# Attention steps reordered so that the two heads of a query tile stand side by side, with their value products issued together

## The chip, the cores and the metric

The kernel runs on one core of one Trainium2 chip. The metric is the device time of one execution in microseconds (us).

## The reference

One layer of a hybrid encoder over 512 prompt tokens and 64 sample tokens, width 2048. A combined projection gives queries, keys and values. Eight pairs of heads attend in a sliding window with a learned sink ("swa"), eight pairs with a forgetting bias over all earlier positions ("fox"); then come the output projection, a feed-forward part with squared ReLU, layer norms and a gate. Cut to the attention:

```python
def sink_attention(q, k, v, mask, sinks):
    s = jnp.einsum("bnqhgd,bnkhd->bnhgqk", q, k, preferred_element_type=jnp.float32) * ATTN_SCALE
    ...
    e = jnp.exp(s - m)
    p = e / (jnp.sum(e, axis=-1, keepdims=True) + jnp.exp(sink - m))
    return jnp.einsum("bnhgqk,bnkhd->bnqhgd", p.astype(v.dtype), v)

def fox_attention(q, k, v, f_q, f_k, pos_q, pos_k):
    s = jnp.einsum("bqhd,bkhd->bhqk", q, k, preferred_element_type=jnp.float32) * ATTN_SCALE
    s = s + jnp.swapaxes(f_q, 1, 2)[..., :, None] - jnp.swapaxes(f_k, 1, 2)[..., None, :]
    s = jnp.where(pos_k[None, :] <= pos_q[:, None], s, -jnp.inf)
    p = jax.nn.softmax(s, axis=-1)
    return jnp.einsum("bhqk,bkhd->bqhd", p.astype(v.dtype), v)
```

## The kernel before

All matmuls of weights and activations are split into a high and a low part, so a projection tile of 128 output features over 576 tokens takes 16 blocks (c = 0 to 15), each of six TensorE matmuls over 288 columns (`products`, line 621). The attention has no stage of its own: its small operations are threaded between the blocks of the projection tiles. `swa_between` calls one attention slot per block (`SWA_SLOTS`, line 106: from block 15 of one tile on, then blocks 0 to 13 of the next), `fox_between` one slot for every three blocks (`FOX_SLOTS`, line 112), and the last fox pair has a table of its own (`LAST_SLOTS`, line 129).

A pair of heads has ten steps (`STEPS`): two heads times four prompt query tiles of 128 rows (qt = 0 to 3) and one sample query tile (qt = 4). `step_of` (line 218) says which step is which head and tile. Each engine writes out the same slots in program order in its own `attend`. In slot j

- PE computes the scores of step j into one of two PSUM banks (lines 858, 859, the mask in 863), transposes the normalised rows of step j-3 (893, 896) into the single PSUM tile `turn_ps`, and multiplies step j-4's transposed rows with the values (913) into `out_ps`;
- DVE takes the row maximum of step j (1694) and normalises step j-1 (1699, 1702);
- ACT takes the exponential of step j (1153) and copies the transposed rows of step j-3 out of `turn_ps` into one of the two buffers of `pt` (the copy helper, line 1089).

The order is held by semaphores: a transposition waits until the copy of the step before it has left `turn_ps` (`turn_out`), a copy waits until the value product that read its `pt` buffer two steps earlier is done (`weighed`), and the exponential of step j stands ahead of the copy of step j-3 on ACT. A head has 64 features, so a value product has a 64-column weight tile; head 0 writes PSUM partitions 0 to 63 of `out_ps`, head 1 partitions 64 to 127. These are the two column tiles of the array. A float32 matmul of this kind is two rows in the trace, each a weight load (PEld) and a matmul (PE).

```python
def step_of(s):
    return (s // 4, s % 4) if s < 8 else (s - 8, 4)
```

So a pair runs head 0's four prompt tiles, then head 1's four, then the two sample tiles.

Of the kernel before, what the change touches and what calls it, by code (L numbers as in the profile page):

```python
# [12 lines left out]
PROMPT, SAMPLE = 512, 64  # L13
# [119 lines left out]
def lin(const, i, step):  # L133

    return const if i is None else i * step + const
# [81 lines left out]

def step_of(s):

    return (s // 4, s % 4) if s < 8 else (s - 8, 4)  # L220

def span(kind, j):

    head, qt = step_of(j)
    if kind == "swa":
        keys = 128 if qt == 0 else 256 if qt < 4 else WIN + SAMPLE
        return 512 * (j % 2) + (SINK_A if head == 0 else SINK_B - keys), 1 + keys
    return (512 * (j % 2), 128 * (qt + 1)) if qt < 4 else (0, PAST + SAMPLE)  # L230
# [8 lines left out]
def build(nc, t):  # L239
# [5 lines left out]
    with outer:  # L245
# [3 lines left out]
        def sem(name):  # L249
            return outer.enter_context(nc.semaphore(name))  # L250
# [80 lines left out]
        fox = ExitStack()  # L331
# [54 lines left out]
        scores_ps, turn_ps, out_ps = misc[:, 0:1024], misc[:, 1024:1536], misc[:, 1536:2048]  # L386
# [25 lines left out]
        def tile_ps(n):  # L412
            return misc_halves(IN_MISC[n]) if n in IN_MISC else tiles_ps[n % 2][:, :, 0:HALF]
# [41 lines left out]
        weighed = sem("weighed")  # L455
# [47 lines left out]
        def settle(eng):  # L503

            eng.sem_inc(settled, 1)
# [109 lines left out]
        def _(pe):  # L615
            def products(dst, hi, lo, xh, xl, first, last, begin=False, parts=(0, 1)):

                ins = None
                for a, (w, x) in enumerate(((hi, xh), (hi, xl), (lo, xh))):
                    for h in parts:  # L620
                        ins = nc.tensor.matmul(dst[:, h, :], w, x[:, h * HALF:(h + 1) * HALF],  # L621
                                               start=first and a == 0, stop=last and a == 2)
                        if begin and a == 0 and h == parts[0]:
                            ins.then_inc(units_begun, 1)
                return ins
# [213 lines left out]
            def attend(kind, j, pair, i=None, dp=0):  # L839

                g0, dg = STEPS * pair, STEPS * dp
                q1, k1, k2 = (sq1, sk1, sk2) if kind == "swa" else (fq1, fk1, fk2)
                p, pt = (s_p, s_pt) if kind == "swa" else (f_p, f_pt)
                if j < STEPS:
                    head, qt = step_of(j)
                    if j == 0:
                        pe.wait_ge(out_free, lin(2 * pair + 1, i, 2 * dp))
                        if kind == "swa":
                            pe.wait_ge(sinks_set, lin(pair + 1, i, dp))
                    both = kind == "fox" and qt == 4  # L850
                    pe.wait_ge(exp_done, lin(g0 + j + (2 if both else 1), i, dg))
                    lhs = slice(128 * qt, 128 * qt + 128) if qt < 4 else slice(TOK - 128, TOK)
                    ins = None

                    def score(at, width, ka, kb, key, mask=None):
                        dst = scores_ps[:, at:at + width]
                        qb = q1 if kind == "swa" else fq2
                        nc.tensor.matmul(dst, q1[:, head, lhs], ka[:, head, key:key + width], start=True, stop=False)  # L858
                        last = nc.tensor.matmul(dst, qb[:, head, lhs], kb[:, head, key:key + width], start=False,  # L859
                                                stop=mask is None)  # L860
                        if mask is not None:
                            m, mw = mask
                            last = nc.tensor.matmul(scores_ps[:, at + width - mw:at + width], ident_r[:, :], m,  # L863
                                                    start=False, stop=True)
                        return last
                    at = 512 * (j % 2)
                    if kind == "swa":
                        at = span(kind, j)[0] + (1 if head == 0 else 0)
                        if qt == 0:
                            ins = score(at, 128, k1, k2, 0, (win_r[:, 128:256], 128))  # L870
                        elif qt < 4:
                            ins = score(at, 256, k1, k2, 128 * (qt - 1), (win_r[:, :], 256))
                        else:
                            score(at, 128, k1, k2, CACHE_COL)
                            ins = score(at + WIN, SAMPLE, k1, k2, PROMPT)
                    else:
                        if qt < 4:
                            ins = score(at, 128 * (qt + 1), k1, k2, 0, (tri_r[:, :], 128))
                        else:
                            score(0, PAST, fc1, fc2, 0)  # L880
                            ins = score(512, SAMPLE, k1, k2, PROMPT, (tri_r[:, 64:128], SAMPLE))
                    ins.then_inc(scored, 1)
                if 3 <= j <= STEPS + 2:
                    s = j - 3
                    head, qt = step_of(s)
                    pe.wait_ge(normed, lin(g0 + s + 1, i, dg))
                    pe.wait_ge(turn_out, lin(g0 + s + 1, i, dg))
                    if qt == 4 and i is not None:
                        settle(pe)
                    cols_ = key_cols(kind, qt, head)  # L890
                    for k, col in enumerate(cols_):
                        if qt < 4:
                            ins = nc.tensor.transpose(turn_ps[:, 128 * k:128 * k + 128], p[:, s % 4, col:col + 128], ident[:, :])  # L893
                        else:
                            keys = SAMPLE if k == len(cols_) - 1 else 128
                            ins = nc.tensor.transpose(turn_ps[0:keys, 64 * k:64 * k + 64], p[64:128, s % 4, col:col + keys],
                                                      ident[64:128, 64:128])
                    ins.then_inc(turned, 1)
                if j >= 4:
                    s = j - 4  # L900
                    head, qt = step_of(s)
                    pe.wait_ge(turn_out, lin(g0 + s + 2, i, dg))
                    if s == 8:
                        pe.wait_ge(exp_done, lin(g0 + STEPS + 2, i, dg))
                    if s == 8 and kind == "fox":
                        pe.wait_ge(cv_landed, lin(16 * (pair - PAIRS) + 16, i, 16 * dp))
                    width = 128 if qt < 4 else SAMPLE
                    dst = out_ps[64 * head:64 * head + 64, 128 * qt:128 * qt + 128] if qt < 4 else \
                        scores_ps[64 * head:64 * head + 64, 512 - SAMPLE:512]
                    vals = value_tiles(kind, qt)  # L910
                    for k, (vt, at) in enumerate(vals):
                        keys = SAMPLE if qt == 4 and k == len(vals) - 1 else 128
                        ins = nc.tensor.matmul(dst, vt[0:keys, at, 64 * head:64 * head + 64],  # L913
                                               pt[0:keys, s % 2, width * k:width * k + width],
                                               start=k == 0, stop=k == len(vals) - 1)
                    ins.then_inc(weighed, 1)

            def key_cols(kind, qt, head):

                if kind == "swa":  # L920
                    first = 1 - head
                    return [first] if qt == 0 else [first, first + 128]
                return [128 * k for k in range(qt + 1)]

            def value_tiles(kind, qt):
                if kind == "swa":
                    return [(sv, 0)] if qt == 0 else [(sv, qt - 1), (sv, qt)] if qt < 4 else [(sv, 5), (sv, 4)]
                return [(fv, k) for k in range(qt + 1)] if qt < 4 else [(c_v, k) for k in range(4)] + [(fv, 4)]
# [27 lines left out]
            def swa_rest(c, pair, i=None, dp=0):  # L956

                if SWA_SLOTS.get(KT + c, SLOTS) < SLOTS:
                    attend("swa", SWA_SLOTS[KT + c], pair, i, dp)
# [101 lines left out]
            for u in range(4):  # L1061
                slot = ring_slot(U_PE + u)
                pe.wait_ge(w_split, RING + U_PE + u + 1)
                for j in range(4):
# [3 lines left out]
                    for k in range(2):  # L1068
                        cut = slice(512 * k + 128 * j, 512 * k + 128 * j + 128)
                        ins = products(tile_ps(n), w_hi[:, slot, cut], w_lo[:, slot, cut], p_hi[:, k, :], p_lo[:, k, :],  # L1070
                                       k == 0, k == 1, begin=j == 0 and k == 0)
# [1496 lines left out]
```

## Time and profile before

| | |
|---|---|
| device time, median of 3 runs | 2665.02 us (2662.77 to 2668.62) |
| profiled execution, span from first to last instruction | 2666.2 us |
| PE busy | 2619.3 us, 98% of the span |
| DVE, ACT, POOL busy | 67%, 42%, 8% |
| TensorE clock granted, mean | 0.991 |
| swa and fox attention | from 108.85 us to about 768 us, between projection matmuls |

The profiled execution's own time is its span, 2666.2 us, within the three runs and 1.2 us over their median. In the rows below, a time is the start in us from the start of the span; "0.42" behind it is how long the row lasted, and "x2" says that two instructions of the same kind stand in one row. Matmuls are pipelined: a row's duration runs past the start of the next matmul, so the cost of one is read from start to start.

### The profile page before, as it was taken

What the parts mean: (1) busy time and instruction counts of PE and PEld (TensorE: products, weight loads), DVE (VectorE), ACT (ScalarE), POOL (GpSimd) and SP (SyncE); (2) the same over time, 40 slices, a digit from 0 to 9 for tenths busy, and PEclk for the clock granted to TensorE, in tenths of its full rate; (3) what the DMA queues carried; (4) which work ended last, traced back from release to release, by engine and by line L of the source; (5) the groups of instructions that cost most, each with busy time, mean ns of one, the idle gap of its engine ahead of it and who ended that gap; (6) DMA issues with size and microseconds to landing.
All of it is one profiled execution on the core that took longest, in us unless ns stands there. A gap on an engine that the chain in (4) does not pass through costs nothing.

```text
span 2666.2 us, 48019 instructions
## 1 busy us (share of the span) xinstructions
PE 2619.3 (98%) x19425; PEld 2547.6 (96%) x19425; DVE 1793.2 (67%) x2364; ACT 1128.6 (42%) x1666; POOL 218.5 (8%) x321
## 2 busy tenths in 40 slices
PE   6999999999999999999999999999999999999998
PEld 6888899999989999999999999999999999999998
DVE  6876534343543488888888888878888888887532
ACT  4544434343522255555555555433333333334421
POOL 0100111121200000000000000210000000000000
PEclk8999999999999989999999999999999999999999
DMA  5311222222232234555555555995566456323231
GB/s 168 122 55 32 76 85 80 78 79 74 93 112 80 81 125 157 214 189 188 189 189 188 188 189 178 331 362 164 166 218 219 138 177 219 105 64 99 98 107 54
DMA packets 222459, 381.80 MB, mean 143 GB/s; under 512 B 17712, under 2 KB 153648, under 8 KB 220336
## 3 DMA queue, kind: packets, MB, share of 16 engines
q1 hardware_dynamic: 181936, 211.40, 25.3%
q0 software_dynamic: 38992, 166.42, 16.8%
q8 instruction: 154, 2.52, 0.4%
q10 hardware_dynamic: 1328, 1.05, 0.1%
q14 instruction: 49, 0.40, 0.0%
HBM read 293.14 MB, written 85.66 MB: 142 GB/s over the span
## 4 chain that ended last, share of the span: by engine, by line
PE 90%; DVE 5%; issue 1%; DMA 1%; ACT 1%; SPq 1%; ACTq 0%; POOL 0%; DVEq 0%
PE tile L700 34%; PE tile L621 31%; PE misc L700 14%; PE misc L913 4%; PE misc L621 2%; PE misc L893 1%; PE misc L859 1%; PE misc L858 1%; DVE w_lo L1574 1%; DVE acc L1664 1%; DMA raw<-in_w 1%; DVE acc L1662 1%; SPq L587 1%; DVE x_lo L1671 0%; PE misc L863 0%
## 5 line engine op out<-in xcount | busy, mean ns | idle before, releaser
L1089 ACT ACTIVATE o_hi<-raw 128x1024 fp32r<-128x1024 f32 x427 | 451.9, 1060 | 686.1 <-PE tile L700 232.5
L2041 DVE TENSOR_TENSOR o_lo<-raw,o_hi 128x1024 fp32r<-128x1024 f32 x427 | 522.2, 1223 | 178.8 <-ACT o_hi L1089 177.6
L621 PE MATMUL tile<-x_hi,w_hi 128*128 128x288 f32 (+1 forms) x2144 | 490.2, 306 | 6.7 <-ACT pe_c L1089 3.0
L621 PE MATMUL tile<-x_hi,w_lo 128*128 128x288 f32 (+1 forms) x2144 | 469.8, 297 | 0.0
L621 PE MATMUL tile<-x_lo,w_hi 128*128 128x288 f32 (+1 forms) x2144 | 468.8, 297 | 0.0
L700 PE MATMUL misc<-dop,o_hi 128*128 128x288 f32 x2048 | 412.9, 296 | 1.9 <-DVE acc L2099 1.8
L621 PEld LDWEIGHTS tile<-x_hi,w_hi 128*128 128x128 f32 (+1 forms) x2144 | 342.7, 188 | 33.5 <-issue 25.4
L700 PE MATMUL tile<-t_r,o_hi 128*128 128x288 f32 x1856 | 370.2, 295 | 0.6 <-DVE c_two L2079 0.6
L621 PEld LDWEIGHTS tile<-x_hi,w_lo 128*128 128x128 f32 (+1 forms) x2144 | 347.2, 188 | 1.4
L621 PEld LDWEIGHTS tile<-x_lo,w_hi 128*128 128x128 f32 (+1 forms) x2144 | 347.0, 188 | 1.4
L700 PEld LDWEIGHTS misc<-dop,o_hi 128*128 128x128 f32 x2048 | 328.2, 188 | 3.5 <-issue 3.5
L700 PE MATMUL tile<-dop,o_hi 128*128 128x288 f32 x1536 | 310.0, 296 | 0.0
L700 PE MATMUL misc<-dop,o_lo 128*128 128x288 f32 x1024 | 301.1, 294 | 0.0
L700 PEld LDWEIGHTS tile<-t_r,o_hi 128*128 128x128 f32 x1856 | 297.0, 188 | 0.8 <-issue 0.8
L1574 DVE TENSOR_TENSOR w_lo<-w_raw,w_hi 128x1024 fp32r<-128x1024 f32 x150 | 181.3, 1223 | 153.5 <-ACT w_hi L1089 153.4
L700 PE MATMUL tile<-t_r,o_lo 128*128 128x288 f32 x928 | 272.5, 294 | 0.0
L700 PEld LDWEIGHTS tile<-dop,o_hi 128*128 128x128 f32 x1536 | 246.3, 188 | 0.1
L700 PE MATMUL tile<-dop,o_lo 128*128 128x288 f32 x768 | 225.8, 294 | 0.0
L700 PE MATMUL tile<-x_hi,o_lo 128*128 128x288 f32 x696 | 204.9, 294 | 0.0
L700 PE MATMUL tile<-x_lo,o_hi 128*128 128x288 f32 x696 | 204.9, 294 | 0.0
L700 PE MATMUL tile<-x_hi,o_hi 128*128 128x288 f32 x696 | 204.8, 294 | 0.0
L700 PEld LDWEIGHTS misc<-dop,o_lo 128*128 128x128 f32 x1024 | 192.9, 188 | 0.0
(278 smaller groups left out, 3800.6 us busy)
## 6 DMA issues: line engine op xcount, KB each, us to landing
w_raw<-in_w SPq DMA_DIRECT2D x150, 512.0 KB, 3.7
raw<-in_w SPq DMA_DIRECT2D x512, 128.0 KB, 2.9
dop<-hid_operands POOLq DMA_DIRECT2D x56, 1152.0 KB, 8.3
raw<-in_w SPq DMA_DIRECT2D x116, 512.0 KB, 4.6
hid_operands<-x_hi POOLq DMA_DIRECT2D x29, 1008.0 KB, 5.0
hid_operands<-x_lo POOLq DMA_DIRECT2D x29, 1008.0 KB, 6.8
h_rows<-acc POOLq DMA_DIRECT2D x8, 1152.0 KB, 5.6
acc<-h_rows POOLq DMA_DIRECT2D x6, 1152.0 KB, 8.0
```

Of the source, the lines that this page charges most:

```text
L587: sp.dma_start(dst_[:, r, b], src_[:, :, par, row, :]).then_inc(raw_landed[n % 2][q], 16)
L621: ins = nc.tensor.matmul(dst[:, h, :], w, x[:, h * HALF:(h + 1) * HALF], start=first and a == 0, stop=last and a == 2)
L700: ins = nc.tensor.matmul(dst, w, b, start=first and a == 0, stop=last and a == 2, skip_group_check=True)
L858: nc.tensor.matmul(dst, q1[:, head, lhs], ka[:, head, key:key + width], start=True, stop=False)
L859: last = nc.tensor.matmul(dst, qb[:, head, lhs], kb[:, head, key:key + width], start=False, stop=mask is None)
L893: ins = nc.tensor.transpose(turn_ps[:, 128 * k:128 * k + 128], p[:, s % 4, col:col + 128], ident[:, :])
L913: ins = nc.tensor.matmul(dst, vt[0:keys, at, 64 * head:64 * head + 64], pt[0:keys, s % 2, width * k:width * k + width], start=k == 0, stop ...
L1089: return nc.scalar.activation(out, in_, func, scale=scale)
L1574: V.tensor_tensor(w_lo[:, ring_slot(u), :], w_raw[:, ring_slot(u), :], w_hi[:, ring_slot(u), :], ALU.subtract)\
L1662: chain.add(V.tensor_tensor(acc[:, c, at], acc[:, c, at], MEANS[L][:, at], ALU.subtract))
L1664: V.tensor_tensor(acc[:, c, at], acc[:, c, at], ROOTS[L][:, at], ALU.mult).then_inc(half_mul if half else ln_mul, 1)
L2041: V.tensor_tensor(o_lo[g % 3][:, :], raw[n % 2][SOURCE[s]][:, :], o_hi[g % 3][:, :], ALU.subtract)\
```

## The change

`step_of` now alternates the heads: step s is head s % 2 of query tile s // 2. On PE the value products are issued only in odd slots from 5 to 13, for both heads of a query tile at once, key block by key block, head 0 then head 1. The even steps use `pt` buffer 0 and the odd ones buffer 1, as before. The other engines' code is untouched, but follows `step_of`.

```diff
 def step_of(s):
-    return (s // 4, s % 4) if s < 8 else (s - 8, 4)
+    return (s % 2, s // 2)
...
-                if j >= 4:
+                if j >= 5 and j % 2 == 1:
                     s = j - 4
-                    head, qt = step_of(s)
+                    qt = step_of(s)[1]
                     pe.wait_ge(turn_out, lin(g0 + s + 2, i, dg))
-                    if s == 8:
+                    if qt == 4:
                         pe.wait_ge(exp_done, lin(g0 + STEPS + 2, i, dg))
-                    if s == 8 and kind == "fox":
+                    if qt == 4 and kind == "fox":
                         pe.wait_ge(cv_landed, lin(16 * (pair - PAIRS) + 16, i, 16 * dp))
...
                     for k, (vt, at) in enumerate(vals):
                         keys = SAMPLE if qt == 4 and k == len(vals) - 1 else 128
-                        ins = nc.tensor.matmul(dst, vt[0:keys, at, 64 * head:64 * head + 64],
-                                               pt[0:keys, s % 2, width * k:width * k + width],
-                                               start=k == 0, stop=k == len(vals) - 1)
-                    ins.then_inc(weighed, 1)
+                        for head in range(2):
+                            rows = slice(64 * head, 64 * head + 64)
+                            ins = nc.tensor.matmul(dst[rows], vt[0:keys, at, rows],
+                                                   pt[0:keys, head, width * k:width * k + width],
+                                                   start=k == 0, stop=k == len(vals) - 1)
+                            if k == len(vals) - 1:
+                                ins.then_inc(weighed, 1)
```

PE in the first swa pair, slots 5 to 7, as the difference of the two orders. Scores are L858 to L863, transpositions L893, value products L913 (before) and L914 (changed), each counted as the program has it, one for two rows of the trace; L621 is the projection block between slots.

```order
 L863 MATMUL misc<-win_r,ident_r 128x256
 L893 MATMUL misc<-ident_r,s_p 128x128 x2
-L913 MATMUL misc<-s_pt,sv 64x128 x2
+L914 MATMUL misc<-s_pt,sv 64x128 x2
...
 L893 MATMUL misc<-ident_r,s_p 128x128 x2
-L913 MATMUL misc<-s_pt,sv 64x128 x2
...
-L893 MATMUL misc<-ident_r,s_p 128x128
-L913 MATMUL misc<-s_pt,sv 64x128 x2
+L893 MATMUL misc<-ident_r,s_p 128x128 x2
+L914 MATMUL misc<-s_pt,sv 64x128 x4
```

Slot 5 now holds the products of both heads of the first query tile (one key block each). Slot 6 has lost its value products: after its transpositions PE goes straight to the projection block. Slot 7 has both heads of the second tile, two key blocks each.

PE in a fox pair, slots 6 and 7, before; nine rows of L621 (three projection blocks, 18 matmuls) lie between the two slots, of which three are shown.

```order
L863 MATMUL misc<-tri_r,ident_r 128x128
L893 MATMUL misc<-ident_r,f_p 128x128 x4
L913 MATMUL misc<-f_pt,fv 64x128 x3
L621 MATMUL tile<-x_hi,w_hi 128x288 x2
L621 MATMUL tile<-x_lo,w_hi 128x288 x2
L621 MATMUL tile<-x_hi,w_lo 128x288 x2
...
L893 MATMUL misc<-ident_r,f_p 128x128
L913 MATMUL misc<-f_pt,fv 64x128 x4
```

The same two slots of the change:

```order
L893 MATMUL misc<-ident_r,f_p 128x128 x2
L621 MATMUL tile<-x_hi,w_hi 128x288 x2
L621 MATMUL tile<-x_lo,w_hi 128x288 x2
L621 MATMUL tile<-x_hi,w_lo 128x288 x2
...
L893 MATMUL misc<-ident_r,f_p 128x128 x3
L914 MATMUL misc<-f_pt,fv 64x128 x4
```

Before, each of the two slots had a batch of value products of one head. Now slot 6 has none, and slot 7 has the batch of both heads of the second query tile (two key blocks, two heads).

## Rows read from the trace of the kernel before

**Rows 1.** The page: busy time of PE; the chain that ended last, by engine.

```profile
PE 2619.3 (98%) x19425; PEld 2547.6 (96%) x19425; DVE 1793.2 (67%) x2364; ACT 1128.6 (42%) x1666; POOL 218.5 (8%) x321
PE 90%; DVE 5%; issue 1%; DMA 1%; ACT 1%; SPq 1%; ACTq 0%; POOL 0%; DVEq 0%
```

**Rows 2.** Windows: busy time per engine, clock; first 30 us of swa, five swa pairs, 6.5 fox pairs.

```profile
100.00:130.00 30.00, 27.23 (x185) 24.33 (x184) 27.19 (x56) 16.34 (x42) 4.94 (x8) 0.94 0.19 62
164.86:294.54 129.68, 128.70 (x912) 110.72 (x911) 82.97 (x201) 63.28 (x195) 6.81 (x14) 1.00 0.16 47
338.63:700.50 361.87, 361.87 (x2704) 337.62 (x2703) 145.87 (x277) 145.30 (x313) 58.99 (x97) 1.00 0.25 79
```

**Rows 3.** Groups by line and form on PE: value products over 128 columns.

```profile
L913 PE MATMUL misc<-f_pt,fv 128*64 128x128 f32 x320 | 48.6, 283 | 0.0
L913 PE MATMUL misc<-s_pt,sv 128*64 128x128 f32 x224 | 38.2, 287 | 0.0
```

**Rows 4.** Timeline of PE, three fox slots: without value products, with two, with eight.

```profile
403.26 0.27 PE L893 MATMUL misc<-ident_r,f_p 128*128 128x128 f32 x1
...
403.63 0.42 PE L621 MATMUL tile<-x_lo,w_hi 128*128 128x288 f32 x2
...
406.37 0.43 PE L913 MATMUL misc<-f_pt,fv 128*64 128x128 f32 x2
406.73 0.53 PE L621 MATMUL tile<-x_hi,w_hi 128*128 128x288 f32 x2
...
417.78 0.28 PE L893 MATMUL misc<-ident_r,f_p 128*128 128x128 f32 x1
417.99 1.09 PE L913 MATMUL misc<-f_pt,fv 128*64 128x128 f32 x8
419.01 0.53 PE L621 MATMUL tile<-x_hi,w_hi 128*128 128x288 f32 x2
419.38 0.42 PE L621 MATMUL tile<-x_lo,w_hi 128*128 128x288 f32 x2
```

**Rows 5.** Timeline of PE, a fox pair's first sample batch.

```profile
382.30 0.68 PE L913 MATMUL misc<-f_pt,c_v 128*64 128x64 f32 x8
382.91 0.32 PE L913 MATMUL misc<-f_pt,fv 64*64 64x64 f32 x2
383.16 0.54 PE L621 MATMUL tile<-x_hi,w_hi 128*128 128x288 f32 x2
383.53 0.30 PE L621 MATMUL tile<-x_lo,w_hi 128*128 128x288 f32 x1
```

**Rows 6.** Timeline, weight loads (PEld) at the head of the batch of eight.

```profile
417.99 0.13 PEld L913 LDWEIGHTS misc<-f_pt,fv 128*64 128x64 f32 x1
...
418.04 0.25 PEld L913 LDWEIGHTS misc<-f_pt,fv 128*64 128x64 f32 x2
```

**Rows 7.** Timeline of all engines, one swa slot and the next one's mask and transposition.

```profile
174.18 0.28 PE L863 MATMUL misc<-win_r,ident_r 128*128 128x256 f32 x1
...
174.50 0.43 DVE L1694 TENSOR_REDUCE stat<-misc 128x1 f32<-128x257 f32 x1 [0.42 <-PE misc L863]
...
174.62 0.65 PE L913 MATMUL misc<-s_pt,sv 128*64 128x128 f32 x4
...
174.97 0.47 ACT L1153 ACTIVATE s_p<-misc,stat 128x257 f32<-128x257 f32 x1 [1.30 <-DVE stat L1694]
...
175.43 0.37 ACT L1089 ACTIVATE s_pt<-misc 128x256 f32<-128x256 f32 x1
...
176.33 0.29 PE L863 MATMUL misc<-win_r,ident_r 128*128 128x256 f32 x1
...
176.46 0.27 PE L893 MATMUL misc<-ident_r,s_p 128*128 128x128 f32 x1
```

**Rows 8.** Timeline, early slot of the same swa pair where PE does wait for the copy.

```profile
169.79 0.27 ACT L1089 ACTIVATE s_pt<-misc 128x128 f32<-128x128 f32 x1
...
170.20 0.41 PE L893 MATMUL misc<-ident_r,s_p 128*128 128x128 f32 x2 [0.20 <-ACT s_pt L1089]
```

More of the change, by code:

```diff
@@ L898, in attend @@
                     ins.then_inc(turned, 1)
-                if j >= 4:
+                if j >= 5 and j % 2 == 1:
                     s = j - 4
-                    head, qt = step_of(s)
+                    qt = step_of(s)[1]
                     pe.wait_ge(turn_out, lin(g0 + s + 2, i, dg))
-                    if s == 8:
+                    if qt == 4:
                         pe.wait_ge(exp_done, lin(g0 + STEPS + 2, i, dg))
-                    if s == 8 and kind == "fox":
+                    if qt == 4 and kind == "fox":
                         pe.wait_ge(cv_landed, lin(16 * (pair - PAIRS) + 16, i, 16 * dp))
                     width = 128 if qt < 4 else SAMPLE
-                    dst = out_ps[64 * head:64 * head + 64, 128 * qt:128 * qt + 128] if qt < 4 else \
-                        scores_ps[64 * head:64 * head + 64, 512 - SAMPLE:512]
+                    dst = out_ps[:, 128 * qt:128 * qt + 128] if qt < 4 else scores_ps[:, 512 - SAMPLE:512]
                     vals = value_tiles(kind, qt)
```

## The prediction

> **What bounds the kernel now.** The page comes first: PE is busy 98% of the span, and the chain that ended last runs 90% over PE [rows 1]. So what is taken off PE in a stretch comes off the time, unless something else there becomes late. The windows say where that could be: in five swa pairs (129.68 us) PE is busy 128.70 us against 82.97 for DVE and 63.28 for ACT, and in fox PE is busy without a gap, at a granted clock of 1.00 [rows 2]. The weight stream is not near a limit there either: the DMA share is 0.16 and 0.25 [rows 2]. The timelines then show what a slot costs on PE, read from start to start.
>
> **The first term: batches of value products that disappear.** A fox slot without value products takes 0.37 us from its single transposition (403.26) to the third projection matmul (403.63) [rows 4]. The same stretch with eight value products takes 417.78 to 419.38, which is 1.60 us [rows 4]. The matmuls themselves cost 0.11 us each: the batch of two lasts 0.36 us (406.37 to 406.73), the batch of eight 1.02 us (417.99 to 419.01), so six more cost 0.66 [rows 4]. Eight are 0.88, and 1.60 - 0.37 - 0.88 = 0.35 us is left over. That is the price of going from a 128-column weight tile to a 64-column one and back, once per batch, whatever its size.
>
> Before, a pair has ten batches, one per step; afterwards five. The batches of slots 4, 6, 8 and 10 go whole: 4 x 0.35 = 1.40 us per pair. Slot 12 loses the first sample batch, but the 64-row transpositions ahead of it still have to be left for the full array. From 382.30 the before kernel needs 1.23 us to the third projection matmul; ten products of 64 columns at about 0.06 (eight start within 0.61 us) and two projection matmuls (0.26, the 0.37 above less a transposition) leave 0.37 us of switching [rows 5]. Between nothing and 0.37 I take 0.25, since a way out remains. Per pair that is 1.65 us, and for 16 pairs **26.4 us**. The number of products, scores, transpositions, copies and DMAs is the same, and no DMA issue is moved past another.
>
> The Trainium skill (TensorEngine Tiling (Array Packing), Key Properties) says that changing the tiling mode drains the engine while changing the tile alone does not. That the 0.35 us appears once per batch agrees with its first half; no row of the kernel before shows its second half.
>
> **The second term: alternating column tiles.** Within a batch the before kernel stays on one column tile, so no row shows what a change of tile costs or gains. The bounds come from the batch itself. Without any gain, a matmul on the other tile still starts 0.11 us after the one before. At best the tiles run side by side, and each change of tile hides one whole matmul. A batch of both heads with n key blocks has 4n rows (two per matmul, two heads) and 2n - 1 changes. At 128 columns that is 1+3+3+3 = 10 changes in a swa pair and 1+3+5+7 = 16 in a fox pair, 8 x 26 = 208 in all, among the 224 + 320 rows of the trace [rows 3]; 208 x 0.11 = 22.9 us at best. That a change of tile costs something is a rival below. I take a value between, from the weight loads: the second load of a batch starts 0.05 us after the first (417.99, 418.04), when the first matmul can begin, and the third with the second matmul 0.11 us later [rows 6]. If loads keep that order, the load for the other tile starts when the matmul ahead of it starts, and the matmul on that tile can follow 0.05 to 0.06 us later instead of 0.11. That gains 208 x 0.054 = **11.2 us**. The sample products stream 64 columns at about 0.06 us, no more than a load, and gain nothing.
>
> **The third term: a wait that appears in swa.** Slots without products get short, and a transposition must still wait for the copy of the step before. In a swa slot the mask matmul starts at 174.18, the maximum at 174.50, the exponential at 174.97 and the copy at 175.43, ending 175.80 [rows 7]. Where PE did wait, its transposition started 0.14 us after the copy's end (170.06 to 170.20) [rows 8]. So the next transposition cannot start before 175.94, which is 1.76 us after the mask. Today the next mask comes after 2.15 us and the transposition 0.13 later [rows 7]: enough. Without the batch of four (4 x 0.11 + 0.35 = 0.79) the next transposition is due 2.15 - 0.79 + 0.13 = 1.49 us after the mask, so PE idles about 0.27 us. This holds in slots 4, 6 and 8, which still have scores: 3 x 0.27 x 8 pairs = **6.5 us** lost. In the first pairs DVE also does gate work and is busy 27.19 of 30 us [rows 2], as much as PE; I take off another **1.5 us** there (nothing to 3.3, the whole first term of two pairs).
>
> In odd slots ACT's copy now waits for head 0's product of the same slot. The batch starts 0.44 us after the mask (174.18 to 174.62) [rows 7]; the sixth of eight rows starts at most 5 x 0.11 later and lasts 0.27, so the product is done 1.26 us after the mask, when the copy starts anyway (175.43 - 174.18 = 1.25) [rows 7]. In a longer batch it is later, but the slot is longer too. Behind the waiting copy stand the next exponential and weight splits, with ACT busy 63.28 of 129.68 us [rows 2]; if the odd slots were as short as the even ones, this would be one more wait of the third term's size. In fox three projection blocks (18 matmuls, about 2.4 us) lie between slots and cover all of this, so both gains count in full there. The last fox pair has one slot per block of two tiles (12 matmuls) and is counted like the others.
>
> **Sum.** 26.4 + 11.2 - 6.5 - 1.5 = 29.6 us. The profiled execution has a span of 2666.2 us, 1.2 us over the median of 2665.02; taken off the median that gives 2635.4, and I say **2636 us**.
>
> **Rivals.**
> *Full overlap of the column tiles.* For it: the rows of a batch are paced by the matmul (0.11 us), and loads of 0.05 us would fit twice into that. Against it: in the batch no load starts ahead of the matmul before it [rows 6]. Then the second term is 22.9, the sum 41.3, and the time 2624 us. The Trainium skill (TensorEngine Tiling (Array Packing), Key Properties) states that different tiles execute weight loads and matmuls in parallel; by that rule this is the case to expect.
>
> *No overlap.* Both tiles are fed from one stream of matmuls, and the 0.11 us stays. For it: no row shows two matmuls of this kind streaming at once. The sum is 18.4 us and the time 2647 us. The Trainium skill (TensorE: Matmul & The Clock Gate, Part 3, The mechanism) says that a load overlaps a running matmul only when the row group differs, which would put load and matmul in series in both kernels; the trace disagrees, since loads start with the matmul ahead of them and the pace is still 0.11 us [rows 4, 6].
>
> *Slower: every change of tile is paid like a change of mode.* Inside each batch the array would empty at head 0 to head 1 and back. The price is what a change inside a batch costs in the sample batch: eight products take 0.61 us up to the next mode's first row, of which 8 x 0.058 is streaming, so 0.15 us [rows 5]. There are 208 changes plus 80 in the sample batches (2 in a swa pair, 8 in a fox pair), 288 x 0.15 = 43 us; against 18.4 gained the time is 2690 us. It decides from 18.4 / 288 = 0.064 us per change on. Against it: one batch per head shows the empty array only where the column count changes.
>
> *The wait takes over in swa.* If copies lag more than the slot shows (DVE's rotations ahead of the maximum), swa keeps none of its 13.2 us and only fox's half of the first term is left: 2652 us. Against it: DVE is busy 64% and ACT 49% of the five pairs [rows 2].
>
> **Chances.** The forecast 0.42, full overlap 0.22, no overlap 0.20, slower 0.07, the wait takes over 0.06, and 0.03 for something within noise. The range 2620 to 2652 holds the first three and the fourth at its edge, with 4 us under the best case for the 0 to 0.37 of the sample slot; it leaves out 0.1 to 0.15. A measurement of this kernel tells about 0.2% (5 us) from no change: faster by more than that 0.90, within it 0.03, slower 0.07.
>
> **What would show it.** A swa pair should shrink from 129.68 / 5 = 25.9 us by 1.65 + 10 x 0.054 - 0.81 = 1.4, a fox pair from 361.87 / 6.5 = 55.7 by 1.65 + 16 x 0.054 = 2.5. In a batch of the changed kernel, starts 0.11 apart within a head and 0.055 at a change of head mean the forecast; a few ns mean full overlap, 0.11 throughout none, 0.2 or more the slower case. PE should show idle time before the transposition of slots 5, 7 and 9 of swa, released by the copy. A granted clock below 1.00 in these stretches, or PE idle in the slots of fox, would make the whole sum wrong.

## The result, and the profile after

The changed kernel takes 2620.29 us, median of four runs (2618.50 to 2621.29), against 2666.64 us for the kernel before (median of four, 2662.77 to 2668.62). The ratio is 0.982, 95% interval 0.9808 to 0.9832: faster by about 46 us, where 30 were forecast. The time lies at the lower edge of the range; taken as 0.982 of the 2665.02 us that the forecast started from it is 2617 us, below the range. The direction, the first term and the wait in swa came as worked out; the second term was too small by a factor of three, and more was lost to waits than forecast.

| | before | changed |
|---|---|---|
| span of the profiled execution | 2666.2 us | 2619.6 us |
| PE busy | 2619.3 us | 2563.5 us |
| a swa pair, first score to first score | 25.93 us | 23.13 us |
| a fox pair | 55.80 us | 51.64 us |
| last fox pair, first score to last value product | 34.94 us | 34.43 us |

The page of the changed kernel, the lines that answer to [rows 1]:

```profile
PE 2563.5 (98%) x19425; PEld 2510.8 (96%) x19425; DVE 1793.5 (68%) x2364; ACT 1127.3 (43%) x1666; POOL 221.6 (8%) x321
PE 88%; DVE 5%; DMA 2%; SPq 2%; ACT 1%; issue 1%; ACTq 0%; POOL 0%; DVEq 0%; POOLq 0%
```

The same number of PE rows is busy for 55.8 us less, and PE still carries the chain. Now the windows, cut at first scores, of a swa pair, a fox pair, the last fox pair and the first two swa pairs (length, then busy time of PE, PEld, DVE, ACT and POOL, granted clock, DMA share, GB/s). Before:

```profile
190.81:216.74 25.93, 25.73 (x184) 22.14 (x183) 16.68 (x41) 12.71 (x39) 0.00 (x0) 1.00 0.14 41
450.24:506.04 55.80, 55.80 (x419) 52.00 (x418) 22.31 (x42) 22.55 (x48) 9.91 (x16) 1.00 0.25 80
731.64:766.58 34.94, 32.76 (x246) 28.98 (x244) 15.92 (x36) 14.52 (x36) 0.42 (x1) 1.00 0.36 137
108.85:164.86 56.01, 53.63 (x364) 45.91 (x365) 47.05 (x102) 26.25 (x79) 0.00 (x0) 0.97 0.12 39
```

Changed:

```profile
186.47:209.60 23.13, 22.87 (x184) 20.33 (x183) 16.31 (x41) 12.57 (x39) 0.00 (x0) 1.00 0.15 46
424.17:475.81 51.64, 51.53 (x420) 49.13 (x418) 22.50 (x42) 22.54 (x48) 10.05 (x16) 1.00 0.26 85
684.76:719.19 34.43, 30.35 (x246) 27.58 (x244) 15.93 (x36) 14.51 (x36) 0.43 (x1) 0.95 0.36 139
107.32:162.78 55.46, 49.57 (x364) 43.71 (x365) 46.36 (x100) 25.87 (x79) 0.00 (x0) 0.94 0.13 39
```

A steady swa pair gives 2.80 us, a fox pair 4.16. In the other two windows PE is busy for 2.4 and 4.1 us less, yet the windows are only 0.5 us shorter: there PE waits instead. The granted clock there is also lower than before, 0.95 against 1.00 and 0.94 against 0.97, which matters below.

The batch itself, in the timeline of PE of the changed kernel: a slot's last transposition group and a batch of 16 rows, and a sample batch.

```profile
408.41 0.49 PE L896 MATMUL misc<-ident_r,f_p 64*128 64x64 f32 x5
408.83 1.09 PE L914 MATMUL misc<-f_pt,fv 128*64 128x128 f32 x16
409.85 0.53 PE L621 MATMUL tile<-x_hi,w_hi 128*128 128x288 f32 x2
...
415.46 0.69 PE L914 MATMUL misc<-f_pt,c_v 128*64 128x64 f32 x16
416.07 0.33 PE L914 MATMUL misc<-f_pt,fv 64*64 64x64 f32 x4
```

Sixteen rows take 408.83 to 409.85, 1.02 us. Eight rows of one head took exactly that before (417.99 to 419.01 in [rows 4]). The second head costs no time. The sample batch says the same of 64 columns: 16 rows in 0.61 us (415.46 to 416.07), where eight took 0.61 [rows 5].

### The profile page after: what moved, and what is told of

The parts are those of the page before. It is cut to its first block, busy times and chain, and to the rows that moved or that the text cites. A ratio compares the mean times of both kernels' runs of the same rounds, so it can differ in the third digit from the quotient of the medians.

```text
span 2619.6 us, 48019 instructions
## 1 busy us (share of the span) xinstructions
PE 2563.5 (98%) x19425; PEld 2510.8 (96%) x19425; DVE 1793.5 (68%) x2364; ACT 1127.3 (43%) x1666; POOL 221.6 (8%) x321
## 4 chain that ended last, share of the span: by engine, by line
PE 88%; DVE 5%; DMA 2%; SPq 2%; ACT 1%; issue 1%; ACTq 0%; POOL 0%; DVEq 0%; POOLq 0%
PE tile L700 34%; PE tile L621 31%; PE misc L700 14%; PE misc L621 2%; PE misc L914 2%; PE misc L893 1%; SPq L587 1%; DMA raw<-in_w 1%; DVE w_lo L1576 1%; PE misc L859 1%; PE misc L858 1%; DVE acc L1666 1%; DVE acc L1664 1%; DVE x_lo L1673 0%; ACT w_hi L1091 0%
## 5 line engine op out<-in xcount | busy, mean ns | idle before, releaser
L621 PE MATMUL tile<-x_hi,w_hi 128*128 128x288 f32 (+1 forms) x2144 | 490.2, 307 | 6.9 <-ACT pe_c L1091 3.0
L621 PE MATMUL tile<-x_hi,w_lo 128*128 128x288 f32 (+1 forms) x2144 | 470.3, 297 | 0.0
L621 PE MATMUL tile<-x_lo,w_hi 128*128 128x288 f32 (+1 forms) x2144 | 468.9, 297 | 0.0
L621 PEld LDWEIGHTS tile<-x_hi,w_hi 128*128 128x128 f32 (+1 forms) x2144 | 344.2, 189 | 23.2 <-issue 14.6
L621 PEld LDWEIGHTS tile<-x_hi,w_lo 128*128 128x128 f32 (+1 forms) x2144 | 347.8, 189 | 1.3
L621 PEld LDWEIGHTS tile<-x_lo,w_hi 128*128 128x128 f32 (+1 forms) x2144 | 347.6, 189 | 1.3
```

## The experiments

**The order of steps alone.** The kernel before with the new `step_of`, value products left one head per slot:

```diff
 def step_of(s):
-    return (s // 4, s % 4) if s < 8 else (s - 8, 4)
+    return (s % 2, s // 2)
```

> The kernel before with the new order of steps alone: value products stay one head per slot, ten batches per pair. If the time came from fewer batches and from alternating column tiles, the order alone gives nothing: 2660 to 2670 us, ratio 0.998 to 1.002, swa pairs 25.9 us and fox pairs 55.8. If the order itself (narrow scores first) was worth something, the pairs shrink here too, ratio 0.995 or less.

Measured: 2668.76 us, ratio 1.0001 (0.9991 to 1.0011). The windows of a swa and a fox pair:

```profile
216.40:242.30 25.90, 25.78 (x184) 22.16 (x183) 16.44 (x41) 12.70 (x39) 0.00 (x0) 1.00 0.13 42
449.89:505.75 55.86, 55.86 (x419) 52.06 (x418) 22.32 (x42) 22.52 (x48) 9.88 (x16) 1.00 0.25 78
```

Both are those of the kernel before within 0.1 us. The order only makes the joint batch possible; it is worth nothing itself.

**Fewer batches without a second column tile.** The changed kernel with head 0's key blocks first, then head 1's, both on the same 64 output partitions:

```diff
-                    for k, (vt, at) in enumerate(vals):
-                        keys = SAMPLE if qt == 4 and k == len(vals) - 1 else 128
-                        for head in range(2):
-                            rows = slice(64 * head, 64 * head + 64)
-                            ins = nc.tensor.matmul(dst[rows], vt[0:keys, at, rows],
+                    for head in range(2):
+                        rows = slice(64 * head, 64 * head + 64)
+                        for k, (vt, at) in enumerate(vals):
+                            keys = SAMPLE if qt == 4 and k == len(vals) - 1 else 128
+                            ins = nc.tensor.matmul(dst[64 * (qt % 2):64 * (qt % 2) + 64], vt[0:keys, at, rows],
```

> As the head-major kernel, but both heads of a batch write the same 64 partitions of PSUM (even query tiles the lower, odd ones the upper), so no batch ever uses two column tiles; what the other head should have written is missing from the output. Theory: this keeps fewer batches and takes all overlap away, so it shows the first term of the prediction by itself with the waits: 26.4 less about 5 to 8 us lost to waits, 2645 to 2648 us. If fewer batches were worth nothing and all of the gain was overlap, 2660 us or more.

Measured: 2649.26 us, ratio 0.9939 (0.9918 to 0.9959), 11 to 22 us less than before. The windows of a swa and a fox pair, and a batch of 16 rows in its timeline of PE:

```profile
212.04:237.24 25.20, 24.90 (x185) 22.23 (x183) 16.36 (x41) 12.70 (x39) 0.00 (x0) 1.00 0.15 44
439.95:494.45 54.50, 54.50 (x419) 52.01 (x418) 22.51 (x42) 22.53 (x48) 10.10 (x16) 1.00 0.25 80
```

```profile
422.90 1.96 PE L914 MATMUL misc<-f_pt,fv 128*64 128x128 f32 x16
424.79 0.53 PE L621 MATMUL tile<-x_hi,w_hi 128*128 128x288 f32 x2
```

The batch takes 1.89 us, the full 16 x 0.11 and the entry. The fox pair gains 55.80 - 54.50 = 1.30 us and the swa pair, where the wait of the third term stands against it, 25.93 - 25.20 = 0.73. Each sample batch has two more mode changes (changes of the shape of the weight tile) than the changed kernel's, since head 1 goes back to the 128-row keys; they cost about 0.15 each by [rows 5], an estimate. So the first term is about 1.6 us per fox pair here, 1.30 measured and 0.30 estimated, against 1.65 forecast. The rest of the changed kernel's gain is overlap.

The time itself flatters this kernel. Its four runs had a mean granted clock of 0.993 to 0.995, against 0.990 to 0.992 in 13 of the 15 runs of the kernel before. The two runs before at 0.995 took 2660.13 and 2661.58 us, the two here at 0.995 took 2647.85 and 2648.35: about 13 us less, not 20. The windows say the same for six steady swa pairs and seven fox pairs, 6 x 0.73 + 7 x 1.30 = 13.5 us. The expected 18 to 21 us had left out the two extra mode changes, 16 x 0.30 = 4.8 us.

**Two column tiles, but not alternating.** As above, with head 1 on its own partitions again (`dst[rows]`).

> The changed kernel, but each batch runs all key blocks of head 0, then all of head 1: five batches per pair, one change of column tile in each. If the engine takes matmuls strictly in program order, only one matmul per batch can overlap (80 batches x 0.11 = 9 us of the about 36 us that overlap gave), and the time is about 2647 us, starts 0.11 us apart in the rows. If matmuls of the other tile are pulled ahead past waiting ones of the same tile, rows again start in twos a few ns apart, and the time is that of the changed kernel, 2618 to 2622 us.

Measured: 2634.76 us, ratio 0.9875 (0.9855 to 0.9895). Neither theory: it lies between the one-tile kernel and the changed one. The timeline of PE shows batches of 8, 12 and 16 rows:

```profile
400.55 0.66 PE L914 MATMUL misc<-f_pt,fv 128*64 128x128 f32 x8
401.14 0.40 PE L621 MATMUL tile<-x_hi,w_hi 128*128 128x288 f32 x1
...
408.41 1.14 PE L914 MATMUL misc<-f_pt,fv 128*64 128x128 f32 x12
409.49 0.40 PE L621 MATMUL tile<-x_hi,w_hi 128*128 128x288 f32 x1
...
415.34 1.58 PE L914 MATMUL misc<-f_pt,fv 128*64 128x128 f32 x16
416.86 0.40 PE L621 MATMUL tile<-x_hi,w_hi 128*128 128x288 f32 x1
```

They take 0.59, 1.08 and 1.52 us. One head's part alone (4, 6 and 8 rows) costs 0.58, 0.80 and 1.02 by the pace of [rows 4] (0.36 for two rows, 0.22 more for each further two). So head 1 ran 0.01, 0.28 and 0.50 us behind head 0. The first row waits 0.05 for its load and each further one 0.11, so these delays fit head 1 starting with head 0's first, third and fifth row. For the batch of 12 the rows show it: three of head 0 have started by 408.685, and the fourth to start, by 408.690, comes too soon for head 0's pace of 0.11 us.

```profile
408.41 0.54 PE L914 MATMUL misc<-f_pt,fv 128*64 128x128 f32 x3
408.41 0.60 PE L914 MATMUL misc<-f_pt,fv 128*64 128x128 f32 x4
```

Each time three rows of head 0 are still to come. In these three batches matmuls for the other tile are thus started past three rows of head 0 that wait ahead of them, and not past more. Alternating block by block never has more than that ahead, so its two heads run side by side from the first row on.

The sample batch shows no overlap of the heads at all:

```profile
422.47 0.68 PE L914 MATMUL misc<-f_pt,c_v 128*64 128x64 f32 x8
423.33 0.68 PE L914 MATMUL misc<-f_pt,c_v 128*64 128x64 f32 x8
```

Head 1 starts 0.86 us after head 0, which is what one head's whole sample batch took before (382.30 to 383.16 in [rows 5]). Here head 0's 64-row block stands between the heads, so the weight tile changes shape there and back.

**The copy ahead of the exponential.** The changed kernel, with ACT's two parts of a slot exchanged where no value product is awaited:

```diff
-                if j < STEPS:
+                def exponential():
...
-                if 3 <= j <= STEPS + 2:
+                def take_turned():
...
+                order_ = (take_turned, exponential) if j % 2 == 0 else (exponential, take_turned)
+                for part in order_:
+                    part()
```

> The changed kernel, with ACT taking the transposed rows ahead of the exponential in even slots (those without value products). Theory of the third term: PE idles in swa because the copy stands behind the exponential; with the copy first it ends about 0.6 us sooner, the idle time before the transpositions of slots 5, 7 and 9 (0.63 us per steady swa pair by the periods) goes, swa pairs shrink from 23.15 to about 22.6 us, and the time falls by 4 to 8 us to 2612 to 2616 us. Rival: the wait only moves to the exponential, which is then late for the next score or the normalisation; then the same 2620 us or more.

Measured: 2613.23 us, ratio 0.9796 (0.9776 to 0.9815). The interval still touches the changed kernel's (0.9808 to 0.9832), so the reading rests on timelines and windows. The place is a swa slot without products. First the timeline of the changed kernel, mask, copy, next mask and transposition:

```profile
195.09 0.29 PE L863 MATMUL misc<-win_r,ident_r 128*128 128x256 f32 x1
...
195.87 0.48 ACT L1155 ACTIVATE s_p<-misc,stat 128x257 f32<-128x257 f32 x1 [1.09 <-DVE stat L1696]
...
196.34 0.38 ACT L1091 ACTIVATE s_pt<-misc 128x256 f32<-128x256 f32 x1
...
196.46 0.28 PE L863 MATMUL misc<-win_r,ident_r 128*128 128x256 f32 x1
196.86 0.41 PE L893 MATMUL misc<-ident_r,s_p 128*128 128x128 f32 x2
```

The mask follows the last one by 1.37 us, and the transposition, due 0.13 later, comes 0.40 later: the 0.27 us of the prediction, behind a copy that ends at 196.72. With the copy first:

```profile
216.69 0.38 ACT L1091 ACTIVATE s_pt<-misc 128x256 f32<-128x256 f32 x1 [0.60 <-PE misc L893]
...
217.08 0.47 ACT L1156 ACTIVATE s_p<-misc,stat 128x257 f32<-128x257 f32 x1
...
217.52 0.28 PE L863 MATMUL misc<-win_r,ident_r 128*128 128x256 f32 x1
217.64 0.38 PE L893 MATMUL misc<-ident_r,s_p 128*128 128x128 f32 x2
```

The transposition comes 0.12 us after the mask, and the windows give 22.60 us for the swa pair, 0.53 less than the changed kernel's:

```profile
207.74:230.34 22.60, 22.48 (x185) 20.22 (x183) 16.35 (x41) 12.78 (x39) 0.00 (x0) 1.00 0.16 48
679.71:713.59 33.88, 30.34 (x246) 27.57 (x244) 15.92 (x36) 14.65 (x36) 0.42 (x1) 0.95 0.37 142
```

That the wait would only move to the exponential is refuted for steady pairs. The last fox pair (second row) still has its clock below 1.00.

**The last fox pair, and the changed kernel again.** The first of these two is the changed kernel without an edit, as a measure beside the second.

> The changed kernel once more, beside the next one on the same chip: ratio to before 0.981 to 0.983, about 2620 us.

Measured: 2620.23 us, ratio 0.9823 (0.9808 to 0.9838), the first result again. The second is the copy-first kernel with one slot moved:

```diff
-LAST_SLOTS = {4: [0], 5: [1, 2], **{c: [c - 3] for c in range(6, 13)}, 13: [10, 11], 14: [12, 13]}
+LAST_SLOTS = {4: [0], 5: [1], 6: [2, 3], **{c: [c - 3] for c in range(7, 13)}, 13: [10, 11], 14: [12, 13]}
```

> The copy-first kernel, with the last fox pair's slot 2 moved from block 5 to block 6 of its tiles. In the changed kernel that slot's score waits 1.9 us for the first exponential and the granted clock drops to half right after it. Theory: with one more block of 12 matmuls between, that wait and the drop go, and the last pair gets 1.5 to 3 us shorter than in the copy-first kernel: 2610 to 2612 us, ratio 0.977 to 0.979. Rival: the chain through ACT and DVE is as long as before and only waits two blocks later; then the ratio of the copy-first kernel, 0.9796, or more.

Measured: 2611.83 us, ratio 0.9785 (0.9771 to 0.9800), the fastest here. Its interval overlaps the copy-first kernel's, so the times alone do not separate them; the last pair in the windows does, by 3.12 us, in one execution of each:

```profile
680.01:710.77 30.76, 28.86 (x245) 26.01 (x244) 15.82 (x36) 14.66 (x36) 0.42 (x1) 1.00 0.40 154
```

The waits of PE, in the last pair of the changed kernel (who waited for whom, total us, times, longest):

```profile
PE misc L858 <- ACT f_p L1155: 1.9, 1, 1.9
PE misc L893 <- ACT f_pt L1091: 0.9, 2, 0.6
PE misc L896 <- ACT f_pt L1091: 0.8, 1, 0.8
PE misc L914 <- ACT f_pt L1091: 0.5, 1, 0.5
```

In the copy-first kernel the last two of these stay as they are and the first two are:

```profile
PE misc L858 <- ACT f_p L1156: 1.9, 1, 1.9
PE misc L893 <- ACT f_pt L1091: 0.3, 1, 0.3
```

With the slot moved as well, again beside the same last two:

```profile
PE misc L893 <- ACT f_pt L1091: 0.3, 1, 0.3
PE misc L858 <- ACT f_p L1156: 0.2, 1, 0.2
```

The waits on the copies had already fallen from 2.2 us to 1.6 with the copy ahead of the exponential. The moved slot takes the score's wait from 1.9 us to 0.2, and the granted clock of the window is 1.00 instead of 0.95. So 1.7 of the 3.12 us are the wait, and the other 1.4 go with the clock: PE is busy 28.86 us instead of 30.34 for the same work.

That the clock stays up because the wait is gone is not shown. In the changed kernel the score's wait ends at 689.01, and the clock is at its lower level, 0.50 or 1.2 GHz, two microseconds later (first row). The order-alone kernel has a wait of 1.9 us there too, and the drop (second row, its last pair, 0.98 us longer than before).

```profile
691.00:693.00 2.00, 2.00 (x11) 2.00 (x11) 0.77 (x3) 0.34 (x1) 0.00 (x0) 0.50 0.98 408
731.61:767.53 35.92, 34.04 (x245) 30.50 (x244) 15.93 (x36) 14.51 (x36) 0.43 (x1) 0.95 0.34 132
```

The kernel before has the same wait and no drop, with a clock of 1.00 in this pair:

```profile
PE misc L858 <- ACT f_p L1153: 1.9, 1, 1.9
PE misc L893 <- ACT f_pt L1089: 0.3, 1, 0.3
```

## Why the prediction was right or wrong

**What bounds the kernel: right.** PE was full in fox and nearly so in steady swa, and what was taken off PE there came off the time: a fox pair is 4.16 us shorter, with PE still busy 51.53 of 51.64 us.

**First term, 26.4 us: right.** The one-tile kernel shows about 1.6 us per fox pair against 1.65, of which 0.30 is an estimate. In swa it was not measured apart from the wait.

**Second term, 11.2 us: this is the step that failed.** It took the overlap at a change of tile for half a row, 0.054 us, where a whole row is hidden. I argued that "the load for the other tile starts when the matmul ahead of it starts", since in the kernel before every load of a batch does so. But all those loads were for the tile of the matmul ahead; the rows could not show what another tile would do. In the changed kernel the 128-column rows, 544 of them, take half the time, 272 x 0.11 = 29.9 us, and the 224 sample rows too, 112 x 0.058 = 6.5 us: about 36 us. Even the rival of full overlap was too small with 22.9, for two reasons. It hid one matmul per change of tile, 2n - 1 of the 4n rows of a batch, but head 1 starts with head 0's first row, so 2n are hidden; and it gave the sample rows nothing because a load lasts as long as their matmul, while the loads of two tiles also run side by side. The rule of the Trainium skill that tiles load and multiply in parallel (TensorEngine Tiling (Array Packing), Key Properties) is what the trace shows: 16 rows of two tiles in the 1.02 us of eight. So is the statement beside it, that a change of tile alone drains nothing: the same batch has seven of them.

That the time still came close to the range is in part luck: the second term was about 25 us too small and the third about 8, and the two errors work against each other. With the waits as forecast it would have been about 2610 us.

**Third term: right in steady swa, too small elsewhere.** The first term as forecast and the second as the batches show it make 26.4 + 36.4 = 62.8 us, and the spans differ by 46.6, so about 16 us were lost, not 8.0. In a steady swa pair the two terms are worth 1.65 + 14 x 0.11 + 4 x 0.058 = 3.42 us, and it gained 2.80: 0.62 lost, 0.81 forecast, and the copy-first kernel returns 0.53 of it. A steady fox pair is worth 1.65 + 20 x 0.11 + 10 x 0.058 = 4.43 us and gained 4.16: 0.27 lost, where nothing was forecast.

The first two pairs are worth 6.8 and gained 0.5 (56.01 to 55.46), where 1.5 us beyond the steady wait was forecast. Part of that is the clock of one execution: the second profile of the changed kernel has the clock of the kernel before, 0.97, and takes 54.10 us.

```profile
108.78:162.88 54.10, 48.20 (x365) 42.33 (x365) 46.19 (x100) 25.91 (x79) 0.00 (x0) 0.97 0.13 40
```

So at equal clock 4.9 us were lost there, and 1.4 more went with the lower clock. PE's waits for ACT's copies in these pairs rise from 2.4 us before (first row) to 5.3 in the changed kernel (second row):

```profile
PE misc L893 <- ACT s_pt L1089: 2.4, 5, 1.0
PE misc L893 <- ACT s_pt L1091: 5.3, 7, 1.8
```

How far DVE's gate work, with DVE busy 46.36 of 55.46 us, makes those copies late was not tried.

The last fox pair was "counted like the others", worth 4.4, and gained 0.5. Blocks 13 and 14 of its tiles hold two slots each, where one head's products had covered the copy of the first slot's transpositions. With the products gone from every second slot, two waits there make 1.3 us (714.19 and 718.46 in the changed kernel) and two in earlier slots 0.9, where the kernel before had one of 0.3. The rest goes mostly with the drop of the clock, which the order alone had as well. Summed, 6 x 0.62 + 7 x 0.27 + 6.3 + 3.9 = 15.8 us are the 16.

**Rivals.** No overlap, the slower case and the wait that eats swa are all refuted: by the 1.02 us of 16 rows, by the same, and by 2.80 us per swa pair. The likeliest case should have been the full overlap.

## What to carry to other kernels

Two small products that write different column tiles can cost as much as one if they are issued close together; interleave them one by one, since here they overlapped only in part when all of one head came before the other, and not at all with a block of another shape between them. Count batches as well as matmuls: on a full TensorE each change between 128-column and 64-column weights and back cost about 0.35 us here, so gathering products of one shape pays by itself. When a slot gets shorter, look for the copy or transposition that its length had covered, above all in the places where the schedule is denser than elsewhere.

## What was not expected of the hardware

Rows for one column tile are started past three waiting rows of the other: head 1's delay behind head 0 was 0.01, 0.28 and 0.50 us for 4, 6 and 8 rows ahead. The weight loads of two tiles overlap as well: 16 sample rows of 64 columns took 0.61 us, as eight had, and the loads start in twos, here the first two of the batch of 16 in the changed kernel.

```profile
408.83 0.14 PEld L914 LDWEIGHTS misc<-f_pt,fv 128*64 128x64 f32 x2
```

The profile's idle time missed the steady wait in swa: rows are drawn to their modelled ends, so a delay of 0.27 us shows only from start to start (0.40 us from mask to transposition instead of 0.13).
